# Bounds-checked accumulating transfers for the expert results of a mixture-of-experts decoder layer

## What was changed

Each accumulating transfer gets an upper bound for its row numbers, SEQ - 1 = 2047, and a number above it is passed over without an error. The numbers of the empty places, 2048 and up, lie above it. Nothing else differs: 47 transfers are still issued, in the same order and with the same waits.

```diff
@@ -2219,7 +2219,7 @@
                     pool.wait_ge(s["y_high"], upto(b))
                     pool.sem_inc(pool_go, 1)
                     pool.indirect_dma_start(out=x3[:, :], out_offset=bass.IndirectOffsetOnAxis(ap=outs[:, b:b + 1], axis=0),
-                                            in_=y[b % 2][:], in_offset=None, compute_op=ALU.add).then_inc(y_out, 16)
+                                            in_=y[b % 2][:], in_offset=None, bounds_check=SEQ - 1, oob_is_err=False, compute_op=ALU.add).then_inc(y_out, 16)
 
                 pool.sem_inc(y_free, 1)
                 gather(0)
```

## The computation

```python
order = jnp.argsort(e_flat)                    # 4096 assignments, sorted by expert
...
padded = ((counts + MOE_BLOCK - 1) // MOE_BLOCK) * MOE_BLOCK   # MOE_BLOCK = 128
...
def expert_block(args):
    xb, e = args
    hid = jax.nn.silu(xb @ w_g[e]) * (xb @ w_u[e])
    return hid @ w_d[e]

ys = lax.map(expert_block, (xs.reshape(n_blocks, MOE_BLOCK, -1), blk_e)).reshape(n_rows, -1)
contrib = ys[dest] * gate_s[:, None].astype(ys.dtype)
return jax.ops.segment_sum(contrib, tok_s, num_segments=t_)
...
x = x + y.reshape(b_, s_, d_)
return rmsnorm(x, norm_final_g)
```

## Baseline

| | |
|---|---|
| median of 3 runs | 2804.95 us (2804.87 to 2807.68) |
| the profiled execution's own time | 2808.96 us |
| its span | 2806.9 us |
| TensorE matmul busy | 2480.0 us (88%) |
| VectorE busy | 1209.5 us (43%) |
| ScalarE busy | 970.6 us (35%) |
| GpSimd busy | 395.2 us (14%) |
| software queue (indirect transfers) | 13536 packets, 49.29 MB |
| the 47 accumulating transfers, busy on GpSimd | 75.2 us, 1599 ns each |
| HBM | 276.77 MB read, 133.69 MB written |

### Its profile

The page is one execution under the profiler, slowest core; times in us unless marked ns, Lnnn a source line. Parts: engine busy times, 40 slices in busy tenths (PEclk is TensorE's granted clock), DMA queues, the critical chain, the costliest instruction groups (busy, mean ns, idle before and its releaser), DMA issues. The chain is left out here.

```text
span 2806.9 us, 40017 instructions
## 1 busy us (share of the span) xinstructions
PE 2480.0 (88%) x14176; PEld 2086.0 (74%) x14176; DVE 1209.5 (43%) x2171; ACT 970.6 (35%) x1801; POOL 395.2 (14%) x626
## 2 busy tenths in 40 slices
PE   7999889999697989879977999994899999999950
PEld 6888778888586867557866888883688888888840
DVE  4222243333564667653212333334455554545343
ACT  4232121111554667551001222220244443434332
POOL 1000001111412232220000000000111111111122
PEclk9999999999799999999998999996799999999975
DMA  6433344444623242336433212213465767577357
GB/s 201 149 135 117 111 170 137 166 136 139 218 61 113 69 153 68 128 112 231 177 130 146 79 71 90 74 69 128 135 219 167 236 230 222 167 217 233 94 114 262
DMA packets 202278, 412.08 MB, mean 147 GB/s; under 512 B 18448, under 2 KB 96560, under 8 KB 200240
## 3 DMA queue, kind: packets, MB, share of 16 engines
q1 hardware_dynamic: 186320, 352.83, 36.1%
q0 software_dynamic: 13536, 49.29, 7.3%
q10 hardware_dynamic: 2304, 8.39, 0.7%
HBM read 276.77 MB, written 133.69 MB: 146 GB/s over the span
## 5 line engine op out<-in xcount | busy, mean ns | idle before, releaser
L2349 PE MATMUL exp_gups<-exp_wh,exp_xT 128*128 128x512 f32 x624 | 247.8, 397 | 4.7 <-DVE exp_wl L2301 3.5
L2351 PE MATMUL exp_gups<-exp_wh,exp_xT 128*128 128x512 f32 x624 | 244.2, 391 | 0.0
L2350 PE MATMUL exp_gups<-exp_wl,exp_xT 128*128 128x512 f32 x624 | 243.7, 390 | 0.0
L2301 DVE TENSOR_TENSOR exp_wl<-raw,exp_wh 128x1024 fp32r<-128x1024 f32 x192 | 220.8, 1219 | 20.5 <-ACT exp_wh L2254 19.3
L844 PE MATMUL mid_job<-hts,mid_w 128*128 128x256 f32 x1536 | 191.8, 283 | 18.4 <-POOLq L645 10.0
L844 PEld LDWEIGHTS mid_job<-hts,mid_w 128*128 128x128 f32 x1536 | 185.6, 190 | 20.6 <-POOLq L645 10.2
L1612 PE MATMUL cross_sc<-wqk,cross_hT 128*128 128x512 f32 x768 | 186.2, 402 | 2.0 <-DVE cross_hT L1781 2.0
L2254 ACT ACTIVATE exp_wh<-raw 128x1024 fp32r<-128x1024 f32 x192 | 185.5, 1053 | 1.4 <-issue 0.4
L445 PE MATMUL front_job<-front_w,hts 128*128 128x512 f32 x768 | 184.6, 398 | 1.5 <-DVE hts L355 1.4
L1612 PE MATMUL cross_acc<-cross_wvo,cross_pT 128*128 128x512 f32 x768 | 179.8, 393 | 0.0
L1612 PEld LDWEIGHTS cross_sc<-wqk,cross_hT 128*128 128x128 f32 x768 | 146.4, 192 | 35.7 <-DVE cross_hT L1781 2.4
(11 more groups left out here) (307 smaller groups left out, 4319.2 us busy)
## 6 DMA issues: line engine op xcount, KB each, us to landing
raw<-in_w_e_gate SPq DMA_DIRECT2D x16, 2048.0 KB, 13.2
raw<-in_w_e_up SPq DMA_DIRECT2D x16, 2048.0 KB, 18.1
raw<-in_w_e_down SPq DMA_DIRECT2D x16, 2048.0 KB, 8.6
hl<-hts SPq DMA_DIRECT2D x8, 2048.0 KB, 10.5
hts<-hl SPq DMA_DIRECT2D x7, 2048.0 KB, 9.1
front_xin<-in_x SPq DMA_DIRECT2D x16, 512.0 KB, 5.6
hi_d<-mid_qk_hi SPq DMA_DIRECT2D x32, 256.0 KB, 3.6
lo_d<-mid_qk_lo SPq DMA_DIRECT2D x32, 256.0 KB, 3.7
```

Source lines behind the costliest of these rows:

```text
L2301: dve.tensor_tensor(wl[:, cols], raw[:, cols], wh[:, cols].bitcast(F32), ALU.subtract).then_inc(s[name], 1)
L2349: pe.matmul(dst, left[:, 0, k, :], wh[:, cols], start=first, stop=False)
L2350: pe.matmul(dst, left[:, 0, k, :], wl[:, cols], start=False, stop=False)
L2351: return pe.matmul(dst, left[:, 1, k, :], wh[:, cols], start=False, stop=last)
```

## Measured

Change in run time: -0.52%.

The kernel takes 2788.84 us, the median of 5 runs (2787.69 to 2792.90), against 2804.87 (2800.64 to 2807.68, 5 runs) before: a ratio of 0.9948, 95% interval 0.9933 to 0.9962, or 16.0 us less. The trace after has 40064 instructions instead of 40017: with the bound, each of the 47 accumulating transfers gets one more register move on GpSimd's sequencer ahead of it, 29 ns long.

What follows compares the result with a forecast made beforehand. The prediction took TensorE to bound the real blocks and the transfers to pace the empty blocks after them. 3 us from the steps plus 9 us from the last three transfers made 12 us off 2804.95: 2793 us, range 2782 to 2806.

Steps and rivals of the forecast that it cites:

- No gain beside the real blocks: Expert phase, 2040 to 2620 us: TensorE busy throughout, so less traffic and earlier landings were worth nothing.
- The issue stays at 1.6 us: GpSimd's issue of each accumulating transfer: claimed to take 1.6 us as before, so no gain there.
- The other side of the forecast: Tail: slower issue or skipped places still costing descriptors; landing 1 us later, some ten add 10 us: 2815; slower had 0.10.
- The last three transfers: After the last gather, each waits on the landing before; empty ones land in about 4 us, not 7 to 8: 9 us.
- The landing itself: Tail: a transfer of no rows was estimated to land in about 4 us instead of 7 to 8.
- The steps before them: Empty blocks while gathers are still issued, 7.2 us a step: 0.5 us less each, 3 us in six.
- two chains of equal length: Same steps: landing of the previous transfer, or gather, transposes, result, transfer; both 14.3 us for two steps, only the first shortened outright.

## Looking back

### Why the prediction was right, and where its terms were small

The main cause of the 16 us: behind the last used block stand eight blocks of empty places (39 to 46 of 0 to 46), there are no expert products to make there, and the transfers of GpSimd set the pace. Empty transfers land in 2.7 to 2.8 us instead of 6.1. With the bound on the last three transfers alone the kernel took 2793.44 us against 2804.22: 10.8 us less. With the bound on the five empty blocks ahead of them it took 2801.78 us, some 2 to 3 us less (ratio 0.9990, interval 0.9981 to 1.0000). With the bound on the 39 blocks that hold real rows it took as long as before (ratio 1.0002, interval 0.9992 to 1.0011).

- **No gain beside the real blocks** (the prediction: TensorE bounds them, so less traffic is worth nothing): right. From the first transfer to that of block 37 lie 653.94 to 654.00 us in all eight kernels profiled, whether the empty places moved bytes or not.
- **The issue stays at 1.6 us:** right. It took 1.60 us with the bound too, and a bound so high that nothing is passed over left the time as it was, 2804.22 us against 2802.92 (ratio 1.0002). The other side of the forecast, an empty transfer that lands later than a full one, had its premise half right: an empty place does keep a packet (1920 more packets under 512 B, the total on the queue unchanged at 13536). But with these packets the whole transfer lands in 2.7 to 2.8 us.
- **The last three transfers: three times 3 us, 9 in all:** right in mechanism, and slightly low. From the issue of block 44 to the next phase went 27.30 us before and 16.23 after, 11.1 us less. Over the five profiles of kernels with full transfers there this end took 24.9 to 27.3 us, mean 26.0, and over the three with empty ones 16.2 to 16.6, mean 16.4; so 9.6 us is the better figure, and some 1.3 us of the 11.1 are the long end of that one execution, in which the full transfer of block 44 took 7.7 us to land where its successors took 6.1 and 6.0. The landing itself was estimated at about 4 us instead of 7 to 8; measured are 2.7 instead of 6.0 to 7.7. The 7 to 8 were the spacing of issues (8.65 and 7.0 us), which holds about 1 us from the landing to the next issue; the 4 us rested on no row. Both figures were about 1 us too high, and that their difference came out near is in part luck.
- **The steps before them: two chains of equal length, of which only one is shortened outright; 0.5 us a step, 3 us in all:** the mechanism right, the size low. The seven steps from the transfer of block 37 to that of block 44 gave 5.0 us (51.47 to 46.51) with the full change and 3.2 to 3.3 with the bound on empty blocks alone. The four profiles of kernels with full transfers in blocks 39 to 43 took 50.5 to 51.5 us for these steps, mean 51.0, so half a microsecond of these gains may be scatter. The transfers land 3.3 us sooner and would have given some 16 us in five steps, had their own landing set the step. What set it is the other chain: transfer, gather issued 1.9 us behind it, transposes, result, transfer. In it only the gather got shorter, and by what it no longer loses to a full transfer ahead of it: in one run with empty and full transfers mixed, gathers reached their transposes in 4.4 and 4.5 us behind empty ones and in 6.1 and 6.2 behind full ones. A gather serves two steps, so 1.7 us are 0.85 a step; the 0.5 of the forecast was a guess that no row of the kernel before gave.

The sum was forecast at 12 us and is 16.0 by the medians, interval about 11 to 19. By the parts read from the traces it is 9.6 for the end and 3.2 to 5.0 for the steps, 13 to 15 us; with the bound on all eight empty blocks and no others the kernel took 13.0 us less. The 1 to 3 us up to 16.0 lie inside the interval and are not assigned. The 20.9 us between the spans of the two profiled executions (2806.9 and 2786.0 us) hold 4.7 us from ahead of the expert phase, which executions of unchanged code there show as well.

The Trainium skill, "DMA: Bandwidth & Descriptors", section "Anatomy of one DMA — SWDGE (gpsimd) path", puts the fixed cost of a DMA from GpSimd at about 2.0 us and adds the bytes at 436 GB/s. The fixed part is 0.7 us below the 2.7 us of the empty transfer. For the 524,288 bytes of a full block the fit adds 1.2 us, an estimate from that page, where the trace has 3.3 to 3.4 us more for the accumulating transfer, some 155 GB/s. Here the measurement decides: by that estimate the last three transfers would have given 3.6 us, where the traces show 9.6 to 11.1.

### What to carry to other kernels

Before valuing traffic that is taken away, split the phase: here 896 empty places in blocks with work were worth nothing, and the transfers of the last three blocks alone gave about two thirds of the gain (10.8 of 16.0 us), since each of them waited for nothing but the landing of the one before. Where two chains give the step together, a shortening of one is worth only what the other one gets too; look at the transfer that is issued right behind the one you lighten. And compare stretches between the same events in two traces, not the spans: here 4.7 us of the difference in spans came from ahead of the code that was changed.

### What the runs showed of the hardware

- A place passed over by the bound keeps its packet in the queue, without its bytes (1920 places, 1920 more packets under 512 B). A transfer of 128 such places lands in 2.7 to 2.8 us; one of 128 full rows (512 KB, accumulating) in 6.1. The transfer of block 44, the third from the end, differs in both kinds: 3.2 to 3.5 us empty, 5.6 to 7.7 full.
- The check of the row numbers costs nothing that shows: 1.60 us of issue with it and without, one more register move of 29 ns on GpSimd's sequencer, and 2804.22 us against 2802.92 (ratio 1.0002) with a bound that passes nothing over.
- A gather issued 1.9 us behind a full accumulating transfer reaches the transposes 1.6 to 1.8 us later than one behind an empty transfer, in one run that had both kinds (6.10 and 6.15 us against 4.48 and 4.37).
- The profile page's line on HBM traffic did not follow the change: it reads 276.77 MB read and 133.69 MB written before and after, while the software queue moved 7.85 MB less. The queue's line is the one to read here.
